# The third column pair of the up stage as seven half-size block products

## The chip, the cores and the metric

The kernel runs on 1 core of a Trainium2 chip, as one launch. The metric is the device time of one execution in microseconds (us). The kernel before was timed three times: 1655.55, 1656.57 and 1657.11 us, so its median is 1656.57 us.

## The reference

One decoder layer over 1024 positions of width 1024 in float32: a mixer (block-sparse attention and mLSTM heads), a cross attention to 256 memory positions, and a gated network, each added to the residual `x`; a last RMSNorm follows. The change lies in the gated network alone:

```
hf = rmsnorm(x, g_ffn[l])
u = causal_dwconv(hf @ w_up[l], ffn_conv_w[l])     # w_up: 1024 x 5632, 3 taps along the positions
a, b = jnp.split(u, 2, axis=-1)                    # 2816 columns each
x = x + (jax.nn.gelu(a, approximate=False) * b) @ w_down[l]
```

## The kernel before, in words

Everything is kept feature by position: partitions are 128 features, the free dimension holds the 1024 positions in two halves of 512. Each float32 product is three fast products: both operands are split into a high part (type fp32r, written by a copy) and a low part (the value minus the high part), and high·high, high·low and low·high are added in PSUM (`product`, L1101 to L1108).

**The up stage** runs over 22 column pairs `p` (`FT`): 128 columns of `a` ("up") and the same 128 of `b` ("gate"). A pair owns four PSUM banks, `4 * (p % 2)` and the three after it, so two pairs alternate. Before this change the first three pairs (`PLAIN = 3`, L46) are made plainly (`plain_tile`, L1628): two tiles, two halves of the positions, eight blocks of the inner dimension, three products: 96 matmuls of 128x512. From pair `PLAIN` on, `seven_products` (L1667) treats the pair as a 2 by 2 block matrix (inner dimension halved, up and gate) against a 2 by 2 block of the activations (inner dimension halved, positions halved) and makes it from seven products `a11·b11, s1·t1, s2·t2, a12·b21, s4·b22, a22·t4, s3·t3` of half the inner dimension: 7 x 4 x 3 = 84 matmuls. The price is sums:

- `t1` to `t4`, differences of activation blocks, are made once, by VectorE before pair 0 (`t_add`, L3085, 8 instructions), and split in pieces: high parts by ScalarE (`t_high`), low parts by VectorE (`t_low`, L3080). `T_SPLITS[4:6]` come in loop turn 1 of both engines, `T_SPLITS[6:]` (`t3`) in turn `PLAIN`.
- `s1` to `s4`, sums of weight blocks, are made for each pair by GpSimd (`sum_operand`, L1012), which also makes all seven low parts (`low_operand`, L1006, L1009); the high parts are ScalarE's (`high_operand`, L2190, L2206). `op_ready` counts finished low parts; TensorE waits for it before each product.
- ScalarE copies products 1 and 2 out of PSUM (`take`, L2183, L2188: `p1_sum`, `p5_sum`) before their banks are used a second time; VectorE adds products up (`second_sum`, L3015; `tile_up`, L3042; `tile_gate`, L3051).

For the plain pairs GpSimd splits the whole weight tile itself, high and low (L913, L918).

**What sets the order.** Each engine runs one list of instructions, written out by hand; they meet only at semaphores. ScalarE's loop over `p` (L2271 to L2313) is, for a pair that is followed by a pair of seven: take product 1 of `p` (when `p` is one of seven); high part `a11` of `p+1`; first convolution tap of the gate of `p-1`; take product 2; high `s1`, `s2` of `p+1`; store `z` of `p-1`, for which it waits until VectorE has multiplied it (`z_made`); high `a12`, `s4` of `p+1`; store `t_new` of `p-1`; first tap of the up tile of `p`; high `a22`; wait for VectorE's taps; Gelu; high `s3`:

```
high_operand(p + 1, "s2")
if p:
    store_z(p - 1)
high_operand(p + 1, "a12")
high_operand(p + 1, "s4")
```

VectorE's loop (L3149 to L3163) is: gate tile of `p-1` (scale by the norm, two taps), `second_sum(p)`, `gated_up(p-1)` (the product `z` at L3065, then `t_new` for the down stage), up tile of `p`. GpSimd's loop over the pairs of seven (L1017 to L1045) is: low `a11`, sums `s1`, `s2`, low `s1`, then sums of down-stage weights where the table `S_AT` (L61) has this pair (L1035; two in each of pairs 5 to 10, one in each of pairs 11 to 20), low `a12`, sum `s4`, low `s2`, `s4`, `a22`, sum `s3`, low `s3`.

`sq` (two buffers) holds the up and gate of pair 0 and lies where `p1_sum`, `p5_sum`, `u_sum` and `v_sum` are later. SyncE loads the weights; the loads of a pair of seven are L709. The down stage reads its weights through eight half slots (`dw_raw`, L533) in the four raw weight buffers.

Of the kernel before, what the change touches and what calls it, by code (L numbers as in the profile page):

```python
# [18 lines left out]
HALF = 512  # L19
# [13 lines left out]
FT = FF // P  # L33
# [9 lines left out]
FIRST = 2  # L43
FIRST_KV = 11 - FIRST + 4 * MH + KT
TILES = FIRST_KV + 4 * KT + 3 * FT
PLAIN = 3  # L46
UP = FIRST_KV + 4 * KT
SEVEN = UP + 2 * PLAIN
DOWN = UP + 2 * FT
# [8 lines left out]
T_SUMS = {2: 0, 4: 1}  # L58
AHEAD = 2
AHEAD_T = 6  # L60
S_AT = [p for p in range(PLAIN + 2, FT - 1) for _ in range(2 if p < PLAIN + 8 else 1)]  # L61
assert len(S_AT) == FT
POOL_LOWS = 7

# [251 lines left out]
def build(nc, x_rows, mem, w_tiles, params, cmp_first, cmp_second, gate_bias, final_gain, out):  # L316
    ctx = ExitStack()
    with ctx:
# [14 lines left out]
        def keep(name, shape, dt=FP32):  # L333
            size = 4
            for s in shape[1:]:
                size *= s
            t = at(name, cursor[0], shape, dt)
            cursor[0] += (size + 31) // 32 * 32
            return t
# [5 lines left out]
        w_raw = [keep(f"w_raw{s}", [P, KT * P]) for s in range(2)]  # L345
# [89 lines left out]
        c = FREE + 20 * KB + 32  # L435
# [73 lines left out]
        def raw_of(p):  # L509

            if p < PLAIN or (p - PLAIN) % 2 == 0:
                return w_raw[1], w_raw[0]
# [17 lines left out]
        z_hi += [part("z_hi4", FREE + 92 * KB, FP32R)[:, :], w_hi[0][:, HALF:]]  # L530
        z_lo += [part("z_lo4", FREE + 94 * KB, FP32R)[:, :], w_lo[0][:, HALF:]]
        W_RING, Z_RING = len(dw_hi), len(z_hi)
        dw_raw = [w_raw[s][:, c:c + HALF] for s in (2, 3, 1, 0) for c in (0, HALF)]  # L533
        half_k = [part(f"h_part{n}", (32 + 2 * n) * KB)[:, :] for n in range(2 * KT)]
        t_part = [half_k[2 * k] for k in range(KT)] + [half_k[2 * k + 1] for k in (4, 5, 6)]
        s_part = [half_k[2 * k + 1] for k in (0, 1, 2, 3, 7)]
# [70 lines left out]

        F1 = SEVEN if PLAIN < FT else DOWN
        t_source = {"t1": (0, slice(0, HALF)), "t3": (0, slice(HALF, SEQ)), "t2": (4, slice(HALF, SEQ)),
# [22 lines left out]
        def _(sp):  # L632
# [78 lines left out]
            def load_s_parts(j):  # L711
                if j < 2:
                    sp.wait_ge(t("t_split").sem, 8)
                else:
                    kept = t(f"s_stored{j % 2}", 16)
                    sp.wait_ge(kept.sem, kept.value())
                k = j % KH
                a, b = ((k, HALF), (KH + k, HALF)) if j < KH else ((k, 0), (k, HALF))
                for c, (tile, col_at) in enumerate((a, b)):
                    slot = t(f"s_loaded{j % 2}", 16)  # L720
                    sp.dma_start(s_new[j % 2][c], w_tiles[FIRST + DOWN + tile, :, col_at:col_at + HALF]).then_inc(
                        slot.sem, slot.up())
# [17 lines left out]

            for p in range(PLAIN, FT):
                if p < PLAIN + 2:
                    sp.wait_ge(weights_split.sem, weights_split.value())
# [5 lines left out]
                for j in range(FT):  # L749
                    if S_AT[j] == p - 1:  # L750
                        sp.wait_ge(t("s_up_made").sem, j + 1)
                        kept = t(f"s_stored{j % 2}", 16)
                        sp.dma_start(s_dram[j // KH, j % KH, :, :], s_new[j % 2][0]).then_inc(kept.sem, kept.up())
                for j in range(FT):
                    if S_AT[j] == p:
                        load_s_parts(j)
# [116 lines left out]
        def _(pool):  # L873
# [143 lines left out]
            for p in range(PLAIN, FT):  # L1017
# [11 lines left out]
                for j in range(FT):  # L1029
                    if S_AT[j] == p:  # L1030
                        slot = t(f"s_loaded{j % 2}", 16)
# [1316 lines left out]
        def _(dve):  # L2348
            t = View()
# [347 lines left out]
            def chained(ins):  # L2697
                ins.then_inc(vector_chain.sem, vector_chain.up())
                dve.wait_ge(vector_chain.sem, vector_chain.value())
# [308 lines left out]
            def after_product(p, k):  # L3008
                prod_done.n = 7 * p + k
                dve.wait_ge(prod_done.sem, prod_done.value())  # L3010

            def bank(p, q):
                return ps[:, 4 * (p % 2) + q, :]

            def second_sum(p):  # L3015

                if PLAIN <= p < FT:
                    dve.wait_ge(t("p1_taken").sem, p - PLAIN + 1)
                    after_product(p, 3)
                    tt(u_sum[:, :], p1_sum[:, :], bank(p, 3), ALU.add).then_inc(u_made.sem, u_made.up())  # L3020
                    dve.wait_ge(u_made.sem, u_made.value())
                    dve.wait_ge(t("p5_taken").sem, p - PLAIN + 1)
                    chained(tt(v_sum[:, :], u_sum[:, :], p5_sum[:, :], ALU.add))
# [125 lines left out]
            for p in range(1, FT + 1):  # L3149
                if p == 1 and PLAIN < FT:  # L3150
                    for name, part in T_SPLITS[2:4]:
                        t_low(name, part)
                tile_gate(p - 1)
                if p == 1 and PLAIN < FT:
                    for name, part in T_SPLITS[4:6]:
                        t_low(name, part)
                if p == PLAIN and PLAIN < FT:
                    for name, part in T_SPLITS[6:]:
                        t_low(name, part)
                second_sum(p)  # L3160
                gated_up(p - 1)
                if p < FT:
                    tile_up(p)  # L3163
# [60 lines left out]
```

## Time and profile before

| | us |
|---|---|
| median of three executions | 1656.57 |
| span of the profiled execution, first to last instruction | 1653.0 |
| what lies around the span (median less span) | 3.57 |
| TensorE busy in the span | 1617.6 |
| VectorE / GpSimd / ScalarE busy in the span | 1204.2 / 873.2 / 725.1 |
| up stage, first to last matmul | about 985 to 1421.9 |

The profiled execution's own time is given only as its span; the rest is put at the difference between the median and the span. Times in rows are us from the start of the span. A busy engine is not always an engine at its full rate: TensorE's matmuls overlap, so the distance between two starts tells more than their lengths.

### The profile page before, as it was taken

What the parts mean: (1) busy time and instruction counts of PE and PEld (TensorE: products, weight loads), DVE (VectorE), ACT (ScalarE), POOL (GpSimd) and SP (SyncE); (2) the same over time, 40 slices, a digit from 0 to 9 for tenths busy, and PEclk for the clock granted to TensorE, in tenths of its full rate; (3) what the DMA queues carried; (4) which work ended last, traced back from release to release, by engine and by line L of the source; (5) the groups of instructions that cost most, each with busy time, mean ns of one, the idle gap of its engine ahead of it and who ended that gap; (6) DMA issues with size and microseconds to landing.
All of it is one profiled execution on the core that took longest, in us unless ns stands there. A gap on an engine that the chain in (4) does not pass through costs nothing.

```text
span 1653.0 us, 22437 instructions
## 1 busy us (share of the span) xinstructions
PE 1617.6 (98%) x8126; PEld 1346.8 (81%) x8126; DVE 1204.2 (73%) x1599; ACT 725.1 (44%) x1389; POOL 873.2 (53%) x676
## 2 busy tenths in 40 slices
PE   7998999999999999999999999999999999999997
PEld 6887888887888888898888878778888888887886
DVE  6765888887788875464555457788887887888955
ACT  5114888885322342253233134344444444533444
POOL 3233555454333334303226343599988878789841
PEclk9999999999999999999999999999999999999999
DMA  5130201110111132242100431345434444874522
GB/s 195 60 131 27 65 27 39 37 42 27 52 64 39 50 117 102 101 154 90 39 26 28 151 115 38 131 166 178 175 134 141 140 145 167 304 282 140 167 82 102
DMA packets 80426, 176.46 MB, mean 107 GB/s; under 512 B 7932, under 2 KB 24508, under 8 KB 80192
## 3 DMA queue, kind: packets, MB, share of 16 engines
q1 hardware_dynamic: 68040, 135.71, 24.1%
q10 hardware_dynamic: 12280, 39.34, 6.3%
q8 instruction: 65, 1.06, 0.3%
q14 instruction: 41, 0.34, 0.1%
HBM read 136.21 MB, written 38.81 MB: 106 GB/s over the span
## 4 chain that ended last, share of the span: by engine, by line
PE 61%; DVE 17%; POOL 10%; ACT 6%; issue 6%; DMA 1%; ACTq 0%; POOLq 0%; DVEq 0%; SPq 0%
PE ps L1104 14%; PE ps L1108 14%; PE ps L1107 14%; DVE x_t L3036 4%; PE ps L1305 4%; POOL sum_s L1015 3%; ACT x_t L2219 2%; PE ps L1327 2%; POOL w_lo L1009 2%; PE ps L1328 2%; DVE x_t L3065 2%; POOL s_new L1035 1%; DVE ps L3028 1%; ACT w_hi L2206 1%; PE ps L1268 1%
## 5 line engine op out<-in xcount | busy, mean ns | idle before, releaser
L1104 PE MATMUL ps<-h_hi,w_hi 128*128 128x512 f32 x1060 | 418.3, 395 | 3.9 <-ACT p_sum L2188 2.3
L1108 PE MATMUL ps<-h_hi,w_lo 128*128 128x512 f32 x1060 | 413.0, 390 | 0.0
L1107 PE MATMUL ps<-h_lo,w_hi 128*128 128x512 f32 x1060 | 412.9, 390 | 0.0
L913 POOL TENSOR_TENSOR w_hi<-w_raw,ones 128x1024 fp32r<-128x1024 f32 x51 | 103.3, 2025 | 493.8 <-PE ps L1104 471.7
L1104 PEld LDWEIGHTS ps<-h_hi,w_hi 128*128 128x128 f32 x1060 | 199.0, 188 | 52.5 <-ACT p_sum L2188 8.7
L1108 PEld LDWEIGHTS ps<-h_hi,w_lo 128*128 128x128 f32 x1060 | 199.0, 188 | 42.3
L1107 PEld LDWEIGHTS ps<-h_lo,w_hi 128*128 128x128 f32 x1060 | 199.2, 188 | 38.5
L952 POOL TENSOR_SCALAR probs<-probs,nsa_inv,gate_sig 128x640 f32<-128x640 f32 (+7 forms) x128 | 100.8, 788 | 128.5 <-DVE nsa_inv L2608 128.3
L3036 DVE SCALAR_TENSOR_TENSOR x_t<-ps,par,x_t 128x1023 f32<-128x1023 f32 x84 | 107.7, 1282 | 72.7 <-ACT x_t L2219 71.2
L918 POOL TENSOR_TENSOR w_lo<-w_raw,w_hi 128x1024 fp32r<-128x1024 f32 x51 | 136.5, 2676 | 3.9
L2391 DVE TENSOR_TENSOR pt_lo<-ps,pt_hi 128x512 fp32r<-128x512 f32 (+6 forms) x148 | 100.4, 683 | 11.9 <-ACT pt_hi L1903 10.2
L2595 DVE TENSOR_REDUCE nsa_shift<-ps 128x1 f32<-128x640 f32 (+7 forms) x128 | 90.1, 704 | 25.4 <-PE ps L1270 11.9
L1903 ACT ACTIVATE pt_hi<-ps 128x512 fp32r<-128x512 f32 (+6 forms) x148 | 87.6, 598 | 33.2 <-PE ps L1305 30.2
L1883 ACT ACTIVATE probs<-ps,nsa_shift 128x640 f32<-128x640 f32 (+7 forms) x128 | 89.4, 699 | 14.1 <-DVE nsa_shift L2595 9.2
L1305 PE MATMUL ps<-ident,probs 128*128 128x128 f32 (+6 forms) x592 | 89.1, 276 | 2.5 <-DVE pt_lo L2391 2.3
L1305 PEld LDWEIGHTS ps<-ident,probs 128*128 128x128 f32 (+6 forms) x592 | 65.9, 136 | 20.1 <-DVE pt_lo L2391 6.1
L1009 POOL TENSOR_TENSOR w_lo<-w_raw,w_hi 128x512 fp32r<-128x512 f32 x38 | 52.4, 1378 | 29.7 <-ACT w_hi L2206 29.7
L2391 DVE TENSOR_TENSOR z_lo<-h_part,z_hi 128x512 fp32r<-128x512 f32 x40 | 58.1, 1465 | 12.9 <-ACT z_hi L2266 12.9
L2883 DVE TENSOR_TENSOR x_t<-ps,x_t 128x1024 f32<-128x1024 f32 x16 | 19.5, 1222 | 63.1 <-PE ps L1108 63.0
L1104 PE MATMUL ps<-z_hi,spare_hi 128*128 128x512 f32 x156 | 61.2, 392 | 1.1 <-DVE z_lo L2391 0.7
L1107 PE MATMUL ps<-z_lo,spare_hi 128*128 128x512 f32 x156 | 60.7, 389 | 0.0
L1108 PE MATMUL ps<-z_hi,spare_lo 128*128 128x512 f32 x156 | 60.7, 389 | 0.0
(415 smaller groups left out, 4027.1 us busy)
## 6 DMA issues: line engine op xcount, KB each, us to landing
w_raw<-in_w_tiles SPq DMA_DIRECT2D x109, 512.0 KB, 3.3
w_raw<-in_w_tiles SPq DMA_DIRECT2D x55, 256.0 KB, 3.2
s_new<-in_w_tiles SPq DMA_DIRECT2D x44, 256.0 KB, 4.0
z_dram<-x_t ACTq DMA_DIRECT2D x21, 512.0 KB, 2.9
b<-z_dram SPq DMA_DIRECT2D x33, 256.0 KB, 3.6
q_st<-q_dram SPq DMA_DIRECT2D x64, 128.0 KB, 2.9
x_dram<-x_t ACTq DMA_DIRECT2D x14, 512.0 KB, 2.8
t_dram<-t_new ACTq DMA_DIRECT2D x22, 256.0 KB, 5.1
```

Source lines behind the costliest of these rows:

```text
L913: pool.tensor_tensor(w_hi[s][:, :], w_raw[s][:, :], ones[:, :].to_broadcast([P, KT * P]), ALU.mult).then_inc(w_hi_made.sem, w_hi_made.up())
L918: pool.tensor_tensor(w_lo[s][:, :], w_raw[s][:, :], w_hi[s][:, :].bitcast(FP32), ALU.subtract).then_inc(weights_split.sem, weights_split.up())
L952: ins = pool.tensor_scalar(row, row, nsa_inv[:, j % 8, br:br + 1], gate_sig[:, i, 3 * h + 1 + br:3 * h + 2 + br], ALU.mult, ALU.mult)
L1104: ins = mm(out_ap, whi, x_hi, start=first, stop=False)
L1107: mm(out_ap, whi, x_lo, start=False, stop=False)
L1108: return mm(out_ap, wlo, x_hi, start=False, stop=last)
L1305: last = transpose(ps[0:width, 4 + k % 2, hd * P:hd * P + P], probs[:, at_p:at_p + width], ident[:, :])
L1883: ins = f(probs[:, P_AT[j]:P_AT[j] + n], ps_flat[:, scores:scores + n], ACT.Exp, bias=nsa_shift[:, j % 8, br:br + 1], accum_out=nsa_sums[: ...
L1903: ins = f(pt_hi[k % 3][0:e, :], bank[0:e, :], ACT.Copy)
L2391: return tt(out_lo, src, hi.bitcast(FP32), ALU.subtract)
L2595: ins = dve.tensor_reduce(nsa_shift[:, j % 8, br:br + 1], ps_flat[:, scores:scores + n], AX.X, ALU.max, negate=True)
L3036: ins = stt(fc[p][i][:, k:SEQ], ps_flat[:, b:b + SEQ - k], conv_f[:, FTAPS - 1 - k, n:n + 1], fc[p][i][:, k:SEQ], ALU.mult, ALU.add)
```

## The change

`PLAIN` becomes 2: pair 2 is made by `seven_products` too, and all that is tied to `PLAIN` (the first pair of seven's operands, the turn in which `t3` is split, the raw buffers of `raw_of`, the first pair of `S_AT`) comes one pair earlier. `S_AT` then starts at pair 4 and has two entries in each of pairs 4 to 8 and one in each of pairs 9 to 20. The first eight loads of the down stage take the raw buffers in another order, since the last two pairs of seven now lie in the other ones. VectorE waits, ahead of the first write of `u_sum`, until pair 0's `z`, which lies in the same place, has been stored.

```diff
-PLAIN = 3
+PLAIN = 2
-S_AT = [p for p in range(PLAIN + 2, FT - 1) for _ in range(2 if p < PLAIN + 8 else 1)]
+S_AT = [p for p in range(PLAIN + 2, FT - 1) for _ in range(2 if p < PLAIN + 7 else 1)]
@@ build
-        dw_raw = [w_raw[s][:, c:c + HALF] for s in (2, 3, 1, 0) for c in (0, HALF)]
+        assert (FT - PLAIN) % 2 == 0
+        dw_raw = [w_raw[s][:, c:c + HALF] for s in (1, 0, 2, 3) for c in (0, HALF)]
@@ second_sum, VectorE
                 if PLAIN <= p < FT:
                     dve.wait_ge(t("p1_taken").sem, p - PLAIN + 1)
+                    if p == PLAIN:
+                        dve.wait_ge(t("z_stored0", 16).sem, 16)
                     after_product(p, 3)
                     tt(u_sum[:, :], p1_sum[:, :], bank(p, 3), ALU.add).then_inc(u_made.sem, u_made.up())
```

## Rows read from the trace of the kernel before

**Rows 1.** The page's busy time of each engine

```profile
PE 1617.6 (98%) x8126; PEld 1346.8 (81%) x8126; DVE 1204.2 (73%) x1599; ACT 725.1 (44%) x1389; POOL 873.2 (53%) x676
```

**Rows 2.** Windows: from:to, length, busy (xcount) PE, PEld, DVE, ACT, POOL, clock, DMA

```profile
1031.86:1053.62 21.76, 21.76 (x98) 18.02 (x97) 18.53 (x14) 7.73 (x10) 10.21 (x6) 1.00 0.42 137
1053.62:1075.37 21.75, 19.71 (x86) 15.61 (x84) 16.09 (x15) 9.91 (x14) 15.81 (x13) 1.00 0.34 121
1075.37:1095.05 19.68, 19.47 (x86) 15.61 (x84) 16.00 (x15) 8.25 (x12) 18.52 (x14) 1.00 0.37 143
1095.05:1212.01 116.96, 116.86 (x506) 93.68 (x504) 97.94 (x93) 49.49 (x72) 107.82 (x78) 1.00 0.50 172
1212.01:1421.70 209.69, 209.69 (x925) 172.62 (x923) 167.69 (x166) 91.71 (x135) 165.70 (x129) 1.00 0.45 150
```

**Rows 3.** Timeline of PE: start, length, instruction, idle before it and releaser

```profile
1063.13 0.50 PE L1104 MATMUL ps<-h_hi,w_hi 128*128 128x512 f32 x1 [1.19 <-ACT p_sum L2188]
...
1192.52 0.39 PE L1104 MATMUL ps<-h_hi,spare_hi 128*128 128x512 f32 x1
...
1421.87 0.40 PE L1104 MATMUL ps<-z_hi,spare_hi 128*128 128x512 f32 x1
```

**Rows 4.** Timeline of ACT and its DMA queue, turns 0 to 3

```profile
1028.10 1.06 ACT L2312 ACTIVATE sq<-sq 128x1024 f32<-128x1024 f32 x1
...
1031.99 2.00 ACT L2177 ACTIVATE t_hi<-x_t 128x1024 fp32r<-128x1024 f32 x2
1040.08 0.33 ACTq L2225 DMA_DIRECT2D z_dram<-sq  x1
...
1046.77 0.62 ACT L2206 ACTIVATE spare_hi<-w_raw 128x512 fp32r<-128x512 f32 x1
...
1052.97 0.63 ACT L2206 ACTIVATE w_hi<-w_raw 128x512 fp32r<-128x512 f32 x1 [0.82 <-DVE x_t L3065]
...
1062.50 0.57 ACT L2188 ACTIVATE p_sum<-ps 128x512 f32<-128x512 f32 x1
...
1074.20 0.63 ACT L2206 ACTIVATE w_hi<-w_raw 128x512 fp32r<-128x512 f32 x1 [5.63 <-DVE x_t L3065]
...
1083.27 0.58 ACT L2188 ACTIVATE p_sum<-ps 128x512 f32<-128x512 f32 x1
```

**Rows 5.** Timeline of DVE ahead of and behind the first multiplication `z`

```profile
1027.44 2.35 DVE L2391 TENSOR_TENSOR t_lo<-x_t,t_hi 128x1024 fp32r<-128x1024 f32 x2
...
1034.64 4.27 DVE L2391 TENSOR_TENSOR t_lo<-x_t,t_hi 128x1024 fp32r<-128x1024 f32 x2
1038.84 1.21 DVE L3065 TENSOR_TENSOR sq<-sq,sq 128x1024 f32<-128x1024 f32 x1
...
1071.13 0.68 DVE L3020 TENSOR_TENSOR u_sum<-p_sum,ps 128x512 f32<-128x512 f32 x1
```

**Rows 6.** Timeline of POOL: last splits of plain tiles, first operands of seven

```profile
1013.33 3.25 POOL L918 TENSOR_TENSOR w_lo<-w_raw,w_hi 128x1024 fp32r<-128x1024 f32 x1
...
1034.30 2.40 POOL L918 TENSOR_TENSOR w_lo<-w_raw,w_hi 128x1024 fp32r<-128x1024 f32 x1
1047.55 1.30 POOL L1009 TENSOR_TENSOR spare_lo<-w_raw,spare_hi 128x512 fp32r<-128x512 f32 x1 [10.85 <-ACT spare_hi L2206]
...
1056.75 1.30 POOL L1009 TENSOR_TENSOR spare_lo<-sum_s,spare_hi 128x512 fp32r<-128x512 f32 x1
...
1090.01 3.97 POOL L1035 TENSOR_TENSOR s_new<-s_new,s_new 128x512 f32<-128x512 f32 x2
```

**Rows 7.** Landing of the transfers issued at L709 and at L2225, in this order

```profile
DMA to landing us min/median/max: 3.1/4.6/8.1
...
DMA to landing us min/median/max: 2.6/2.9/7.6
```

**Rows 8.** Timeline of PE at its very first matmuls

```profile
10.62 0.63 PE L1107 MATMUL ps<-h_lo,wf_hi 128*128 128x512 f32 x1
...
15.74 0.49 PE L1107 MATMUL ps<-h_lo,wf_hi 128*128 128x512 f32 x1
```

## The prediction

> **What bounds the kernel now.** I read first the busy time of each engine: TensorE works 1617.6 of 1653.0 us [rows 1], and one 128x512 matmul less should be one step less on the path. Then the windows, one for each part of the up stage [rows 2]. The last plain pair (1031.86 to 1053.62) has TensorE busy all of its 21.76 us: 96 matmuls, 0.2267 us from start to start. The eleven pairs from 1212.01 to 1421.87 (the end of the stage is the next product's start in [rows 3]) are as dense: 209.86 / 11 = 19.08 us each, 84 matmuls of 0.2271. Two stretches are not. The first pair of seven takes 21.75 us where 19.08 would do, and its window shows TensorE idle for 2.04 us; the timeline of PE gives the wait of its fourth product, 1.19 us for ScalarE's copy at L2188 [rows 3]. And seven pairs after it are long: 19.68 us for pair 4, then 116.96 / 6 = 19.49 us for each of pairs 5 to 10, those in which GpSimd also makes two weight sums of the down stage. So the plain start and the late pairs are bound by TensorE, but the beginning of the seven-product stretch is bound by a ring of ScalarE, VectorE and GpSimd. The reader should see in [rows 4] where this ring stands still: ScalarE's `a12` copies at 1052.97 and 1074.20 wait for VectorE's `z` (L3065), since the store of `z` stands ahead of them in its list.
>
> **What is removed.** Pair 2 has 12 matmuls fewer (96 to 84): 12 x 0.2267 = 2.7 us of TensorE, on the path. That is the whole direct gain; GpSimd's four full-width splits of that pair become eleven half-width instructions, and VectorE gets the adds, both beside TensorE. The table of weight sums has five pairs with two entries instead of six: one pair at 19.08 instead of 19.49, a further 0.4 us.
>
> **What is moved: the first pair of seven starts at 1031.86.** Nothing ahead of it changes on TensorE. I go down the lists of the three other engines with durations of the present trace.
>
> *Loads.* They are released when GpSimd has split pair 1's gate tile, 1013.33 + 3.25 = 1016.58 [rows 6], and land within 8.1 us [rows 7], by 1025.5 with the second issue. ScalarE's `a11` copy now follows pair 0's Gelu. That begins at 1028.10; in the present trace such a copy begins 0.97 us after a Gelu of this length began, and GpSimd's low part 0.78 us after the copy (1046.77, 1047.55) [rows 4, 6]. So low `a11` runs from 1029.85 to 1031.15, in time, and the sums `s1`, `s2` are done at 1033.8. ScalarE's `s1` copy stands behind two `t_high` copies that end at 1033.99; low `s1` then runs from about 1034.6 to 1035.9. TensorE wants it at 1031.86 + 12 x 0.227 = 1034.58: it stands for 1.3 us, and its second product ends at 1038.6.
>
> *The store of z.* `a12` waits for pair 0's `z`. This is the step that decides. VectorE's list up to there is unchanged: it comes to `T_SPLITS[4:6]` at 1034.64 and today needs 4.27 us for what took 2.35 us one turn earlier [rows 5]. GpSimd's L918 of pair 2 runs from 1034.30 to 1036.70 [rows 6]: VectorE's first instruction seems to wait for its end, and 2.14 us after that end `z` begins (1038.84). L918 is gone in the change, but low `s1` is there from 1034.6 to 1035.9. I take `z` to begin at 1035.9 + 2.14 = 1038.05, 0.8 us earlier than now. Bounds: no collision, 1034.64 + 2.27 = 1036.9; collision as today, 1038.84.
>
> The Trainium skill ("SBUF — State Buffer", "Who interferes with whom") says that a VectorE instruction with two SBUF inputs and a GpSimd instruction that reads SBUF lock each other out, the second waiting for the whole of the first. The trace agrees with it: 1036.70 + 2.14 is exactly 1038.84. A plain reading of the 4.27 us as this instruction's own length would give the later bound and 0.8 us more in the end.
>
> *From z to the copy of product 1.* The store is issued 1.24 us after `z` begins and `a12` 0.38 us after that (1040.08; 1052.59 to 1052.97 has the same step): 1039.65. From an `a12` copy to `take` of the next pair's first product there are 9.53 us the first time (1052.97 to 1062.50) and 9.07 us the second (1074.20 to 1083.27) [rows 4]: between them lie low `a12`, sum `s4`, high `s4`, the first tap of the up tile, VectorE's taps, Gelu, high `s3`, none of them on TensorE. With 9.3 us the copy of product 1 of pair 2 begins at 1048.95, where today that of pair 3 begins at 1062.50. The ring starts 13.5 us earlier than it does now, while TensorE starts it 21.76 us earlier. The bounds of `z` and of the 9.3 us make this 14.9 and 12.5.
>
> *What TensorE does meanwhile.* The third product (`s2`) needs GpSimd's fourth low part: 5.08 us from the `a12` copy to the end of L1009 at 1056.75 + 1.30 [rows 4, 6], less 0.4 us for a collision with `t_new` there: 1044.4. That is 5.8 us of idling after 1038.6. It ends at 1047.1 and the fourth product waits until 1049.6, 2.5 us; the fifth waits 1.1 us for `p5_sum`. Sum: 1.3 + 5.8 + 2.5 + 1.1 = 10.7 us, and pair 2 ends at 1031.86 + 19.08 + 10.7 = 1061.7. The other way round: from the first `take` on, everything repeats today's sequence one pair index lower and 13.5 us earlier, so pair 3 begins at 1075.37 - 13.5 = 1061.9. The two agree; I go on with the second.
>
> **The sum.** Today pair 10 begins at 1192.52 [rows 3], after pair 4 and five pairs with two weight sums. The changed kernel has come as far when pair 9 begins, at 1192.5 - 13.5 = 1179.0. Then 13 pairs of 19.08 us remain: 1427.1, against 1421.9 now. The change costs 5.2 us; with the bounds of the shift, 3.8 to 6.2. Nothing in the down stage reads the clock time of the up stage: its first loads hang on the last pairs' counts as before, and the new order of `dw_raw` only follows the raw buffers. The span becomes 1653.0 + 5.2 = 1658.2; with 3.57 us around it (median less span) the predicted time is 1661.8.
>
> **Edits at nothing.** The new wait of VectorE for `z_stored0` stands ahead of `u_sum` of pair 2, which by the shift runs at 1071.13 - 13.5 = 1057.6 [rows 5]. The store is issued at 1039.3 and landed after 7.6 us at most [rows 7], 1046.9: cover 10.7 us; behind the wait would stand `u_sum`, for which the seventh product waits. GpSimd's two weight sums (3.97 us [rows 6]) come into pair 4 instead of pair 5, at the same place in the ring as before. `t3` is split 13.5 us earlier, and the loads of weights into its old places still wait for it.
>
> **The rivals.**
> 1. *TensorE falls to half its clock in the 5.8 us gap and stays there.* In the first matmuls of the kernel the starts are 0.427 us apart (10.62 to 15.74, 12 steps) where they are 0.227 later, after 10 us without a matmul [rows 8]. The granted clock reads 1.00 in all windows, and no idle stretch inside the stage was longer than 1.2 us, so the trace does not show what 5.8 us do. If only the third product runs at the low level, it takes 12 x 0.427 = 5.1 us instead of 2.7, ends at 1049.5, and the cost lies inside the 2.5 us wait: near nothing. If it stayed low for the rest of pair 2, five products at 0.427 us take 5 x 5.1 us from 1044.4: 1070.0 instead of 1061.9, of which the five pairs at 19.49 give back 5 x 0.4 = 2.1 and the absorbed waits of pair 3 some 0.5. That leaves 5.5 us: 1667.3. The Trainium skill ("TensorE: Matmul & The Clock Gate", "Part 1: The HAM clock gate") has the half rate as the state of an idle array and the full rate as the reward of sustained work; it speaks for a fall here, not for one that stays.
> 2. *The ring is quicker than in my reading* by two microseconds or more (`z` free of collisions, quick GpSimd instructions): shift of 15.5, cost 3.2 us or less, centre 1659.0. For it: GpSimd has less to do before 1034; against: the 14.9 bound.
> 3. *Not slower: TensorE stays the bound because the ring keeps up.* Then 12 matmuls and one long pair are saved, 2.7 + 0.4 us: 1653.5. The place is ScalarE's `a12` behind the store of `z`. It decides at a shift of 13.5 + 5.2 = 18.7 us, that is, if the `a12` copy came at 1034.5 instead of 1039.65. TensorE's 98% busy speaks for it; but VectorE's taps of pair 0 end only at 1034.7, and `z` needs them, so it takes an error in my reading of the lists.
>
> **How the numbers follow.** Forecast 0.70, rival 1 0.08, rival 2 0.14, rival 3 0.08. A change under 0.2% (3.3 us) can't be told from none here. Slower (above 1659.9): the forecast but for 0.02, and rival 1: 0.76. Same: rival 2, 0.03 of rival 3 and the 0.02: 0.19. Faster: 0.05. The range, 1658.5 to 1666.0, holds the forecast's bounds (1660.4 to 1662.8), a microsecond of scatter, most of rival 2 and the milder half of rival 1.
>
> **What would show it.** TensorE has 8126 - 12 matmuls. In the window of pair 2 it idles some 10.7 us in four pieces, the longest near 5.8 us, ahead of the product with `t2`; pair 3 begins near 1062, the down stage near 1427. ScalarE's first `w_hi` copy of the stretch waits for VectorE's `z` and begins near 1039.7; five, not six, pairs of 19.5 us follow. I am wrong if pair 2 shows less than 6 us of idling, if the pairs behind it are not as long as today's, or if the matmuls behind the gap run at 0.43 us for more than the third product.

## The result, and the profile after

The change makes the kernel slower: 1660.90 us (median of 7, 1659.48 to 1662.51) against 1656.57 us (median of 7), recorded ratio 1.0029 with an interval of 1.0020 to 1.0038 (the two medians alone give 1.0026). The profiled execution has a span of 1658.2 us and took 1659.99 us.

The windows of the changed kernel, with the columns of [rows 2]; the first is the new pair of seven, the second the pair after it, the third the five pairs with two weight sums, the fourth the thirteen others:

```profile
1031.93:1061.49 29.56, 22.63 (x85) 17.47 (x84) 23.12 (x20) 13.69 (x20) 19.29 (x15) 0.88 0.27 91
1061.49:1081.22 19.73, 19.48 (x85) 15.61 (x84) 16.05 (x15) 8.24 (x12) 18.57 (x14) 1.00 0.39 145
1081.22:1178.76 97.54, 97.46 (x422) 78.06 (x420) 81.67 (x78) 41.22 (x60) 89.57 (x65) 1.00 0.50 168
1178.76:1426.45 247.69, 247.69 (x1093) 204.21 (x1092) 198.36 (x196) 108.16 (x159) 197.22 (x153) 1.00 0.45 149
```

Pair 2 takes 29.56 us where it took 21.76 as a plain pair: 2.7 us of matmuls are gone and 10.5 us have come, beyond the 19.05 us that the 84 matmuls of a late pair take. The pairs with two sums are still 97.54 / 5 = 19.51 us, the rest 247.69 / 13 = 19.05. The down stage begins at 1426.45, 4.6 us later than in [rows 3].

Where the 10.5 us lie, in TensorE's timeline (start, length, and in brackets the idle time with what ended it; `...` stands for rows left out):

```profile
1034.42 0.39 PE L1109 MATMUL ps<-h_hi,spare_lo 128*128 128x512 f32 x1
1037.18 0.47 PE L1105 MATMUL ps<-t_hi,spare_hi 128*128 128x512 f32 x1 [2.37 <-POOL spare_lo L1010]
...
1039.79 0.39 PE L1109 MATMUL ps<-t_hi,spare_lo 128*128 128x512 f32 x1
1044.33 0.77 PE L1105 MATMUL ps<-t_hi,spare_hi 128*128 128x512 f32 x1 [4.15 <-POOL spare_lo L1010]
1044.90 0.63 PE L1108 MATMUL ps<-t_lo,spare_hi 128*128 128x512 f32 x1
...
1049.59 0.63 PE L1105 MATMUL ps<-h_hi,w_hi 128*128 128x512 f32 x1
1050.02 0.46 PE L1108 MATMUL ps<-h_lo,w_hi 128*128 128x512 f32 x1
...
1053.20 0.50 PE L1105 MATMUL ps<-h_hi,w_hi 128*128 128x512 f32 x1 [0.41 <-ACT p_sum L2189]
```

The two long waits are for GpSimd's low parts. Together with the 0.41 us ahead of the fifth product they are the 6.9 us in which TensorE is idle (29.56 less 22.63 busy). Counted by starts, the second product comes 2.5 us and the third 4.4 us late; the third then takes 5.3 us to the start of the fourth where 12 starts take 2.7, and the fifth comes 0.9 us late: 2.5 + 4.4 + 2.5 + 0.9 = 10.3. Behind the second wait the starts are 0.43 us apart, and the window of that stretch has the granted clock at half (1.2 GHz) and then back:

```profile
1044.30:1050.00 5.70, 5.67 (x13) 4.42 (x14) 3.71 (x3) 3.55 (x7) 4.71 (x4) 0.50 0.03 11
1050.00:1053.00 3.00, 2.79 (x12) 1.95 (x10) 2.16 (x2) 3.00 (x4) 2.92 (x4) 0.97 0.60 193
```

ScalarE's timeline, which answers to [rows 4] (store of `z`, copy `a12`, `take` of product 1, `take` of the next pair), and VectorE's, which answers to [rows 5]:

```profile
1039.28 0.33 ACTq L2226 DMA_DIRECT2D z_dram<-sq  x1
1039.65 0.63 ACT L2207 ACTIVATE w_hi<-w_raw 128x512 fp32r<-128x512 f32 x1 [4.58 <-DVE sq L3068]
...
1048.66 0.58 ACT L2189 ACTIVATE p_sum<-ps 128x512 f32<-128x512 f32 x1
...
1069.44 0.57 ACT L2189 ACTIVATE p_sum<-ps 128x512 f32<-128x512 f32 x1
```

```profile
1006.33 14.05 DVE L3097 TENSOR_TENSOR x_t<-x_t 128x1024 f32<-128x1024 f32 x8 [0.27 <-ACT x_t L2172]
...
1034.70 3.42 DVE L2392 TENSOR_TENSOR t_lo<-x_t,t_hi 128x1024 fp32r<-128x1024 f32 x2
1038.04 1.21 DVE L3068 TENSOR_TENSOR sq<-sq,sq 128x1024 f32<-128x1024 f32 x1
...
1057.30 0.67 DVE L3023 TENSOR_TENSOR u_sum<-p_sum,ps 128x512 f32<-128x512 f32 x1
```

### The profile page after: what moved, and what is told of

Read it like the earlier page. It is cut to its first block, busy times and chain, and to the rows that moved or that the text cites. A ratio compares the mean times of both kernels' runs of the same rounds, so it can differ in the third digit from the quotient of the medians.

```text
span 1658.2 us, 22431 instructions
## 1 busy us (share of the span) xinstructions
PE 1617.7 (98%) x8114; PEld 1346.5 (81%) x8114; DVE 1209.6 (73%) x1606; ACT 729.0 (44%) x1398; POOL 875.7 (53%) x683
## 4 chain that ended last, share of the span: by engine, by line
PE 59%; DVE 15%; POOL 10%; issue 7%; ACT 6%; DMA 2%; ACTq 0%; SPq 0%; POOLq 0%; DVEq 0%
PE ps L1105 14%; PE ps L1109 13%; PE ps L1108 13%; DVE x_t L3039 4%; PE ps L1306 4%; ACT x_t L2220 2%; POOL sum_s L1016 2%; PE ps L1328 2%; POOL w_lo L1010 2%; PE ps L1329 2%; DVE x_t L3068 2%; POOL w_lo L1066 2%; ACT w_hi L2207 1%; DVE ps L3031 1%; POOL s_new L1036 1%
## 5 line engine op out<-in xcount | busy, mean ns | idle before, releaser
L1105 PE MATMUL ps<-h_hi,w_hi 128*128 128x512 f32 x1040 | 410.2, 394 | 2.3 <-DVE late_q L2633 1.1
L1109 PE MATMUL ps<-h_hi,w_lo 128*128 128x512 f32 x1040 | 405.3, 390 | 0.0
L1108 PE MATMUL ps<-h_lo,w_hi 128*128 128x512 f32 x1040 | 405.1, 390 | 0.0
L914 POOL TENSOR_TENSOR w_hi<-w_raw,ones 128x1024 fp32r<-128x1024 f32 x49 | 98.3, 2007 | 483.7 <-PE ps L1105 462.1
L1105 PEld LDWEIGHTS ps<-h_hi,w_hi 128*128 128x128 f32 x1040 | 195.4, 188 | 48.9 <-ACT p_sum L2189 6.0
L1109 PEld LDWEIGHTS ps<-h_hi,w_lo 128*128 128x128 f32 x1040 | 195.3, 188 | 41.4
L919 POOL TENSOR_TENSOR w_lo<-w_raw,w_hi 128x1024 fp32r<-128x1024 f32 x49 | 131.6, 2686 | 3.8
L2392 DVE TENSOR_TENSOR pt_lo<-ps,pt_hi 128x512 fp32r<-128x512 f32 (+6 forms) x148 | 100.3, 683 | 12.0 <-ACT pt_hi L1904 10.3
L1105 PE MATMUL ps<-t_hi,spare_hi 128*128 128x512 f32 x160 | 63.4, 396 | 6.5 <-POOL spare_lo L1010 6.5
L2884 DVE TENSOR_TENSOR x_t<-ps,x_t 128x1024 f32<-128x1024 f32 x16 | 19.5, 1222 | 63.1 <-PE ps L1109 63.1
L1109 PE MATMUL ps<-t_hi,spare_lo 128*128 128x512 f32 x160 | 63.2, 395 | 0.0
L1108 PE MATMUL ps<-t_lo,spare_hi 128*128 128x512 f32 x160 | 63.2, 395 | 0.0
```

What stands on the lines that cost most here:

```text
L914: pool.tensor_tensor(w_hi[s][:, :], w_raw[s][:, :], ones[:, :].to_broadcast([P, KT * P]), ALU.mult).then_inc(w_hi_made.sem, w_hi_made.up())
L919: pool.tensor_tensor(w_lo[s][:, :], w_raw[s][:, :], w_hi[s][:, :].bitcast(FP32), ALU.subtract).then_inc(weights_split.sem, weights_split.up())
L1105: ins = mm(out_ap, whi, x_hi, start=first, stop=False)
L1108: mm(out_ap, whi, x_lo, start=False, stop=False)
L1109: return mm(out_ap, wlo, x_hi, start=False, stop=last)
L2392: return tt(out_lo, src, hi.bitcast(FP32), ALU.subtract)
```

## The experiments

My theory at the outset: the ring of ScalarE, VectorE and GpSimd can't start a pair earlier, because VectorE comes to pair 0's `z` only at 1038, and ScalarE's `a12` stands behind the store of it. The rivals: the loss is the half clock; or ScalarE's and GpSimd's lists, or the loads, are late by themselves; or seven products don't pay. The edits below are shortened; words behind `#` are mine.

Single executions of one kernel scatter by some 3 us. In the traces of all these kernels pair 1 ends between 1031.9 and 1033.3, and what lies behind the first matmul of the down stage takes 229.8 to 233.0 us, so I compare single traces by a length inside them: from the end of pair 1's matmuls to the first matmul of the down stage, "the stage" below. "z" and "take" are the starts of pair 0's multiplication and of the first copy of product 1, counted from the same point. For kernels with three or four plain pairs the point is the first pair of seven less 21.76 us for each plain pair from pair 2 on.

| kernel | plain pairs | z | take | first pair of seven | stage |
|---|---|---|---|---|---|
| before | 3 | 6.98 | 30.64 | 21.75 | 390.0 |
| changed | 2 | 6.11 | 16.73 | 29.56 | 394.5 |
| a12_first | 2 | 6.11 | 16.59 | 29.42 | 394.4 |
| busy_gap | 2 | 6.10 | 16.79 | 29.62 | 394.7 |
| short_adds | 2 | 2.12 | 12.77 | 25.62 | 390.5 |
| lows_two | 2 | 6.46 | 18.17 | 30.99 | 396.0 |
| lows_three | 3 | 7.63 | 31.29 | 22.82 | 390.7 |
| scalar_highs | 3 | 6.17 | 29.83 | 20.90 | 389.6 |
| plain_four | 4 | 6.99 | 47.55 | 19.04 | 388.6 |
| lows_four | 4 | 7.63 | 47.55 | 19.04 | 388.5 |

**a12_first**: the copies ahead of the store, in turn 1.

```diff
-                if p:
+                if p and p != PLAIN - 1:
                     store_z(p - 1)
                 high_operand(p + 1, "a12")
                 high_operand(p + 1, "s4")
+                if p and p == PLAIN - 1:
+                    store_z(p - 1)
```

> The changed kernel, with one swap in ScalarE's list in turn 1 alone: the copies a12 and s4 of pair 2 stand ahead of the store of pair 0's z, not behind it. My theory (ScalarE's list holds the ring back: a12 waits for VectorE's z): the a12 copy moves from 1039.65 to about 1035.1, TensorE's third product from 1044.3 to about 1041.4, the first tap of pair 1's up tile from 1043.4 to 1041.2 (then VectorE's scaling at 1041.1 releases it), and the copy of product 1 from 1048.66 to about 1046.4. Pair 3 begins near 1059.3 instead of 1061.5, and the whole is 2.2 us faster than the changed kernel: span 1656.0. Rival A (VectorE's load alone sets the ring, wherever the copy stands): the copy moves, product 1 is taken at 1048.7 as before, span 1658.2. Rival B (the half clock is what costs): the shorter gap keeps the clock, matmuls after it run at 0.227, and the gain is more than 2.5 us.

Measured: 1660.97 us, ratio to the kernel before 1.0026 (1.0016 to 1.0037), span 1659.6. The copy did move, to 1035.28, and the third product began 1.05 us earlier in its pair, but then the fourth waited 1.29 us for the copy of product 1: nothing came of it. VectorE and GpSimd in this kernel, merged timelines:

```profile
1037.30 2.27 POOL L1010 TENSOR_TENSOR w_lo<-w_raw,w_hi 128x512 fp32r<-128x512 f32 x1
1039.53 2.24 POOL L1016 TENSOR_TENSOR sum_s<-w_raw,sum_s 128x512 f32<-128x512 f32 x1
```

```profile
1038.34 2.31 DVE L3070 TENSOR_TENSOR sq<-sq,sq 128x1024 f32<-128x1024 f32 x1
1040.68 1.63 DVE L3083 TENSOR_TENSOR t_new<-sq 128x512 f32<-128x512 f32 x1
1042.24 1.22 DVE L3033 TENSOR_TENSOR ps<-ps,r_bc 128x1024 f32<-128x1024 f32 x1
```

GpSimd's instructions, 1.26 us before, are now 2.2 us, and VectorE's `z` and `t_new` take 3.94 instead of 1.90: now that they run side by side they wait for each other. VectorE's next scaling ends at 1043.5, and with it the first tap comes at 1043.55, 0.1 us from where it was. So the order in ScalarE's list was not the cause by itself: without it the collision of VectorE and GpSimd brings the same time. My theory falls in this point; what stays is rival A's part of it, VectorE's own list.

**busy_gap**: 21 more matmuls behind the second product.

```diff
+                if p == PLAIN:
+                    half_product(p, 1, "s1", "t1", 2, silent=True)   # as before, but counts nothing
+                    for k in range(7):                               # into bank 3, which product 3 overwrites
+                        ins = product(ps[:, 3, :], w, hi[:, k % 4, :], lo[:, k % 4, :], k == 0, k == 6)
+                    ins.then_inc(prod_done.sem, prod_done.up())
```

> The changed kernel with 21 more matmuls (4.8 us at 0.227) of pair 2 between its second and third product, into the bank that the third then overwrites; they fill the 4.5 us gap. They do nothing for the output. My theory: the half clock seen from 1044.3 to 1050.0 lies inside the wait for ScalarE's copy of product 1 and costs nothing. So the third product runs at 0.227 from about 1044.9, the fourth still begins near 1050, pair 3 near 1061.5, span 1658.2 within 0.4. Rival (the half clock costs what it takes, 12 x 0.2 us): the span falls by 1 to 2.4 us.

Measured: 1660.66 us, ratio 1.0026 (1.0017 to 1.0036), span 1657.3, stage 394.7. The window of pair 2 has the full clock:

```profile
1032.26:1061.88 29.62, 24.67 (x106) 19.48 (x105) 23.12 (x20) 13.68 (x20) 19.39 (x15) 1.00 0.27 93
```

TensorE's timeline in it:

```profile
1047.60 0.39 PE L1109 MATMUL ps<-t_hi,spare_lo 128*128 128x512 f32 x1
1049.68 0.50 PE L1105 MATMUL ps<-h_hi,w_hi 128*128 128x512 f32 x1 [1.69 <-ACT p_sum L2198]
```

The fourth product waits all the same, 1.69 us, now for ScalarE alone: 29.62 us against 29.56, so the half clock cost nothing. In the changed kernel the slow third product held the fourth back by some 0.3 us (the copy had ended at 1049.24, the product began at 1049.59), and the fifth product's wait, 0.41 us there and 0.89 here, took that up.

**short_adds**: VectorE's list shortened ahead of the stage.

```diff
                     dve.wait_ge(t("t_made").sem, t("t_made").value())
+                if name in ("t2", "t4"):
+                    dst, a, b = dst[:, :, 0:8], a[:, :, 0:8], b[:, :, 0:8]
                 tt(dst, a, b, ALU.subtract).then_inc(t("t_made").sem, t("t_made").up())
```

> The changed kernel with VectorE's four adds for t2 and t4 cut to 8 of 512 columns; it leaves out most of these two differences, so its time alone is of interest. My theory (what makes the change slow is that VectorE's preparation, 14.05 us of adds ahead of pair 0's first tile, is due one pair earlier): VectorE is 7.5 to 8 us earlier from there on, pair 0's z begins near 1030.3 instead of 1038.0, the copy of product 1 near 1041 instead of 1048.66, pair 2 idles some 2 to 3 us instead of 10.5, and with no pair longer than in the changed kernel the span is 7.5 to 8 us shorter, near 1650.4: the change would then bring its 2.7 us against the kernel before. Rival A (ScalarE's and GpSimd's own lists or the loads for the new pair hold it back): pair 2 still idles over 7 us and the span stays above 1654. Rival B (the loss is the clock): no product at 0.43 us and the span falls only by as much as the clock took, under 2.5 us.

Measured: 1656.19 us, ratio 1.0007 (0.9998 to 1.0017), span 1655.1. The adds took 10.03 us instead of 14.05, not 6.5: the first two short ones took 4.15 us together, beside GpSimd's splits of pair 1's gate tile.

```profile
1012.99 4.15 DVE L3099 TENSOR_TENSOR x_t<-x_t 128x16 f32<-128x16 f32 x2
```

```profile
1012.04 2.60 POOL L914 TENSOR_TENSOR w_hi<-w_raw,ones 128x1024 fp32r<-128x1024 f32 x1 [8.35 <-PE ps L1105]
1014.72 2.39 POOL L919 TENSOR_TENSOR w_lo<-w_raw,w_hi 128x1024 fp32r<-128x1024 f32 x1
```

So the dose was half of what I meant, and the response was exact: z 3.99 us earlier, take 3.96, first pair of seven 3.94 shorter, stage 4.0 shorter. My figures for the time and the span were missed with the dose, and rival A's bound (a span above 1654) was met by the letter; its cause, lists of ScalarE and GpSimd that are late by themselves, doesn't give a shift of one for one. Rival B falls: the half clock came here too, from the sixth matmul of the third product (1042.96), and the pair still got 3.94 us shorter. So the end of VectorE's preparation sets the loss. What the run doesn't separate is VectorE's own list from what hangs on it: ScalarE's copy of `s1` and GpSimd's low parts came 4.0 us earlier as well.

**lows_two, lows_three, lows_four**: low parts of `t1`, `t2` on GpSimd.

```diff
-            split_pairs((F1 - UP) // 2 - 1)
+            split_pairs(1)
+            t_low_aside(0); t_low_aside(1)     # pool.tensor_tensor(lo, t_raw, hi, subtract)
+            if PLAIN > 2: split_tile(1)
+            t_low_aside(2); t_low_aside(3)
+            if PLAIN > 2: split_tile(0)
+            if PLAIN > 3: split_pairs(PLAIN - 3)
@@ vector
-                for name, part in T_SPLITS[:2]: t_low(name, part)
-                    for name, part in T_SPLITS[2:4]: t_low(name, part)
```

> The changed kernel with the low parts of t1 and t2 (four instructions) made by GpSimd, which stands idle from 1016.6 to 1029.9, instead of VectorE. Nothing is left out. My theory (each us by which VectorE comes earlier to pair 0's z shortens the stage by as much): VectorE is rid of 4.6 us and loses up to 2.4 of it by adds that wait behind GpSimd's new instructions; from pair 2's first matmul to the down stage 390 to 392.3 us instead of 394.5, span 1653.7 to 1656. Rival (GpSimd's list is as tight as VectorE's there, its a11 low part comes late): pair 2 starts late or stands as long as before, span over 1657.5.

> The kernel before (three plain pairs) with the low parts of t1 and t2 made by GpSimd, two behind pair 1's gate tile and two behind pair 2's up tile. Nothing is left out. My theory: the ring gets a lead of 2 to 4.6 us over its present start; the 2.7 and 0.6 us that pairs 3 and 4 stand go, and what is left of the lead hides some of the six long pairs: stage shorter by 2.5 to 5 us, span 1648 to 1650.5, and the fastest of all so far. Rival (pair 3's waits have nothing to do with VectorE's start): span 1653.

> Four plain pairs with the same move as in lows_three. My theory: plain_four has lead enough already for its first four pairs, more lead hides more of the long pairs: 0 to 1.5 us less than plain_four's 1652.3, span 1650.8 to 1652.3, so that three plain pairs are now the better number by about 2 us, the 2.7 us of the matmuls less what is not hidden. Rival (a lead isn't kept, the long pairs cost 0.43 each): span 1652.3 exactly as in plain_four.

Measured: 1661.28 us (1.0036, 1.0023 to 1.0050), 1656.87 (1.0007, 0.9998 to 1.0016) and 1654.53 (0.9992, 0.9983 to 1.0002); spans 1661.5, 1655.1, 1653.0. The move won nothing, and the trace of lows_two says why: VectorE's adds grew by 4.0 us where its list had lost 4.7, and GpSimd's two instructions took 6.71 us.

```profile
1007.48 18.06 DVE L3117 TENSOR_TENSOR x_t<-x_t 128x1024 f32<-128x1024 f32 x8 [0.27 <-ACT x_t L2190]
```

```profile
1017.75 6.71 POOL L1007 TENSOR_TENSOR t_lo<-x_t,t_hi 128x1024 fp32r<-128x1024 f32 x2
1028.85 4.76 POOL L1007 TENSOR_TENSOR t_lo<-x_t,t_hi 128x1024 fp32r<-128x1024 f32 x2 [4.40 <-ACT t_hi L2197]
```

In lows_two GpSimd also came late to `a11`, and pair 2 began 1.9 us late, as the rival had it. But the rule held where I had not meant to test it: in lows_three z came 0.65 us later than before, take 0.65 and the end of the stage 0.7. In lows_four z came 0.65 us later than in plain_four too, but take and stage did not move (47.55, and 388.5 against 388.6): with a fourth plain pair the ring has a lead, and a late VectorE costs nothing.

**scalar_highs**: one GpSimd instruction less, by ScalarE, for each gate tile of pairs 1 and 2; three plain pairs.

```diff
+            def gate_high(p):                  # scalar, where it stands idle
+                f(w_hi[0][:, :], w_raw[0][:, :], ACT.Copy).then_inc(t("ln_step").sem, 1)
@@ gpsimd
-            split_pairs((F1 - UP) // 2 - 1)
+            for n in range(1, PLAIN):
+                split_tile(1)
+                low_after_scalar(n)
```

> The kernel before (three plain pairs) with the high parts of the gate tiles of pairs 1 and 2 copied by ScalarE (1.1 us each, where it stands idle) and no longer multiplied by GpSimd (1.9 to 2.7 us each). Nothing is left out. My theory: VectorE's adds wait for one GpSimd instruction less, 12 to 12.5 us instead of 14.05; the t_lo pair at 1034.6, less what it comes earlier, takes some 3.2 instead of 4.27; VectorE reaches pair 0's z 2 to 3 us earlier, and the 3.3 us that pairs 3 and 4 stand fall by as much: from pair 2's first matmul to the down stage 387.3 to 388.3 us instead of 390.0, span 1650.4 to 1651.2. It would be the fastest kernel of the study by 1 us. Rival A (pair 3's waits are not VectorE's doing): 390.0, span 1653.0. Rival B (GpSimd's low part, no longer behind its own high part, meets another of VectorE's instructions, as when t1 and t2 were moved): VectorE's start moves by less than 1 us and the stage is 389.3 or longer.

Measured: 1655.56 us, ratio 0.9995 (0.9986 to 1.0004), span 1653.7. The adds fell to 12.53 us, but in turn 1 ScalarE's copy had to wait for TensorE until 1033.67 and VectorE for ScalarE's next, so z came only 0.8 us earlier; take 0.8, first pair of seven 0.85 shorter. Pairs 9 and 17 were 0.3 us longer than their neighbours, from a cause that stays open, and 0.5 us is left in the stage, where I had expected 1.7 to 2.7. Of VectorE's 2 to 3 us a third came; rival B's bound held, not its reason.

**plain_four**: one plain pair more than before.

```diff
-PLAIN = 2
+PLAIN = 4
-S_AT = [... for _ in range(2 if p < PLAIN + 7 else 1)]
+S_AT = [... for _ in range(2 if p < PLAIN + 9 else 1)]
```

> The changed kernel with four plain pairs instead of two, one more than before the change; the table of weight sums starts at pair 6, with two in each of pairs 6 to 12. It undoes the change and goes one step beyond it. My theory: the ring is in time when it starts 21.8 us later, so the 12 matmuls a pair are worth their 2.7 us. Against the kernel before: 2.7 more for the matmuls, 0.4 for a seventh long pair, 2.0 less since the first pair of seven no longer stands, some 1.5 more in the second, whose turn holds the t3 split: 2 to 3 us slower than before, span near 1655.5, and 2.7 faster than the changed kernel. So the optimum of the number lies at three. Rival (each pair made by sevens costs more than it brings, wherever it is): faster than before.

Measured: 1655.53 us, ratio 0.9994 (0.9985 to 1.0004), span 1652.3: level with the kernel before, where I had expected 2 to 3 us more. Its windows from the first pair of seven, four pairs, five pairs, and the rest:

```profile
1075.47:1151.63 76.16, 76.16 (x337) 63.08 (x336) 62.35 (x58) 33.24 (x48) 65.74 (x47) 1.00 0.44 153
1151.63:1248.92 97.29, 97.21 (x422) 78.06 (x420) 81.43 (x77) 41.22 (x60) 89.32 (x65) 1.00 0.48 162
1248.92:1420.50 171.58, 171.58 (x758) 141.85 (x756) 136.87 (x136) 75.29 (x111) 134.43 (x105) 1.00 0.49 158
```

Four pairs at 19.04, two of them with two sums. The ring has a lead here: product 1 of pair 5 is taken from 1100.62 to 1101.20, 1.5 us before TensorE starts the fourth product (1102.67), and the lead pays for the `t3` turn and for the first long pairs. In excess of 19.05 us a pair it loses 2.0 us; the kernel before loses 2.7 + 0.6 + 2.6 = 5.9. That is 3.9 more, the 2.7 us of the matmuls and 1.2 over, most of the 1.4 that separate the stages, 390.0 and 388.6. The rival (a pair made by sevens costs more than it brings, wherever it is) holds for the third pair alone, by these 1.4 us; from the fourth on such a pair takes 19.04 to 19.5 us against a plain one's 21.76.

**sums_later, spread_after, spread_before, spread_four**: where GpSimd's weight sums stand.

```diff
-                (block of S_AT sums behind low_operand("s1", ...))
+                (the same block ahead of low_operand("s3", ...))          # sums_later
-S_AT = [... range(2 if p < PLAIN + 7 else 1)]
+S_AT = [... range(2 if p in (6, 8, 10, 12, 14) else 1)]                   # spread_after; others alike
```

> The changed kernel with GpSimd's sums of down-stage weights moved from behind low s1 to behind sum s3, where GpSimd stands 0.9 us for ScalarE's copy. My theory (pairs 4 to 8 are 19.5 us long because the ring with GpSimd's 3.97 us is longer than TensorE's 84 matmuls): the ring shrinks by 0.9 us to 18.6 and TensorE's 19.06 is the bound, pairs 4 to 8 take 19.06 to 19.1, the span falls by 5 x 0.43 = 2.1 us to 1656.1. Rival (the long pairs come from the transfers of the sums, or of TensorE's own waits): they stay at 19.5, span 1658.2.

> The changed kernel with the same 22 down-stage weight sums, but the pairs with two of them at 6, 8, 10, 12 and 14 instead of 4 to 8. My theory (a pair with two sums is 19.5 us long in the ring and one with one sum is shorter than TensorE's 19.06, so a lone long one is made up): all pairs from 5 on take 19.04 to 19.15, the span falls by 1.5 to 2.1 us, to 1656.1 to 1656.7. Rival (a pair with two sums costs 0.43 us wherever it is): span 1658.2.

> The kernel before with two sums in pairs 7, 9, 11, 13, 15 and 17 instead of 5 to 10. My theory: its six long pairs lose their 0.43 us each, 2 to 2.6 us faster than before, span 1650.4 to 1651.0. Rival (the cost goes with the sums): span 1653.0.

> Four plain pairs (as in plain_four, span 1652.3) with two sums in pairs 7, 9, 11, 13, 15, 17 and 19 instead of 6 to 12. My theory: the 2.1 us by which its pairs 8 to 12 exceed 19.04 go, span 1650.2 to 1650.6, level with spread_before or a little faster. Rival (with a lead of the ring the sums are hidden in part already, and the rest is something else): over 1651.5.

Measured, in this order: 1658.95 us (1.0016, 1.0007 to 1.0026), 1660.93 (1.0031, 1.0019 to 1.0044), 1655.97 (1.0003, 0.9993 to 1.0012) and 1654.59 (0.9994, 0.9984 to 1.0004). The spreading failed: a lone pair with two sums takes 19.40 to 19.56 us too, the stage stays at 394.5, 390.0 and 388.4. The pairs between are TensorE's 19.05 and give the ring no lead back; only the lead from the start hides a long pair, as in spread_four, where the first two cost nothing and the third 0.3. The rival was right: 0.43 us each, wherever they are. sums_later made two of the long pairs 19.04, one 19.35 and three (one of them with a single sum) 19.64 to 19.67. VectorE's `z` took 2.20 us there, but it takes that in the changed kernel's pairs too, while its add at L3026 took 1.7 us instead of 1.1; which of these meetings with GpSimd makes the pair long is not shown. Its stage is 394.2, 0.3 us below the changed kernel's. Its median is 2.0 us below, and in its trace the difference lies behind the stage, where it took 229.8 us, the least of all traces, against 231.75; whether that is the edit or scatter stays open.

Nothing here beats the kernel before by more than can be told: the four with intervals below or around it (plain_four, spread_four, lows_four, scalar_highs) reach 1.0002 to 1.0004 at their upper ends.

## Why the prediction was right

The forecast was 1661.8 us in a range of 1658.5 to 1666.0, and 1660.90 was measured. Point by point, as it was put and as the trace has it:

- *2.7 us saved by 12 matmuls*: x8114 against x8126, and the thirteen last pairs at 19.05. Right.
- *The first operands in time, `s1` late*: low `a11` 1029.90 (1029.85 said), low `s1` from 1034.70. It took 2.33 us, since VectorE got in first, so the first wait was 2.5 us instead of 1.3; the second was shorter by about as much (4.4 instead of 5.8, and the third product began at 1044.33, 1044.4 said). Only the split between them was wrong.
- *z at 1038.05*: 1038.04, but not by the order of things that was put. I had VectorE wait for the end of low `s1`. In the trace VectorE's first low part of `t4` runs from 1034.70 unhindered (1.22 us), GpSimd's low `s1` stands behind it, and VectorE's second (2.28 us from 1035.83) stands behind low `s1`:

```profile
1034.70 2.33 POOL L1010 TENSOR_TENSOR spare_lo<-sum_s,spare_hi 128x512 fp32r<-128x512 f32 x1 [0.85 <-ACT spare_hi L2207]
```

  In either order VectorE waits for one GpSimd instruction of some 1.2 us, so the sum is the same; that it was met to 0.01 us is luck. Nor was "exactly 1038.84" a test of the lock, since the 2.14 us had been taken from the same two times.
- *a12 at 1039.65*: 1039.65. *take at 1048.95*: 1048.66, since from a12 to take it was 9.01 us, below the two rows I had averaged. *Pair 3 at 1061.9*: 1061.49.
- *Five long pairs, then 13 of 19.08*: pair 9 at 1178.76 (1179.0 said); the thirteen took 19.05 each, and the down stage began at 1426.45 (1427.1 said). So the down stage comes 4.6 us later than before where 5.2 was said.
- *The half clock, if it comes, lies inside the next wait*: it came, for 13 matmuls, and busy_gap shows that it cost nothing. So there were not four idle pieces but three, 6.9 us in sum: the slow third product filled the fourth. One of the 13 matmuls belongs to the fourth product, which by the letter was a sign of being wrong; it cost nothing either.
- *A cost of 5.2 us*: this is where the 0.9 us between 1661.8 and 1660.90 lie. The medians differ by 4.3 us, the starts of the down stage by 4.6: the step from `a12` to take was put 0.3 us too long and the thirteen late pairs 0.4 us in sum. The 3.57 us around the span have no part in it, though they are too large (all executions that are listed with their spans have 1.7 to 2.1 us): span and rest add up to the median before whatever their shares. That the span came out as forecast, 1658.2, is luck: behind the stage the changed kernel's trace has 0.6 us more than the trace before (231.75 and 231.13), which lies within the scatter and makes up for the 0.6 by which the stage's cost had been put too high.
- *The decisive place, "ScalarE's `a12` behind the store of `z`"*: half wrong. a12_first took it away and nothing changed. The wait was there, but behind it stands VectorE's list, and all that GpSimd does earlier costs VectorE the same. What moves the result is the end of VectorE's preparation: short_adds and lows_three have it at one for one, in both directions, and scalar_highs for the first pair of seven (0.8 us and 0.85), all with two or three plain pairs. Rival 3 had a slip besides: its shift of 18.7 us is where the change costs nothing, and its 1653.5 us would need 3.1 us more.
- The edits at nothing were nothing: the store of `z` was issued at 1039.28 and landed 2.6 us later, and `u_sum` came at 1057.30.

## What to carry to other kernels

A cheaper way of computing that needs preparation on another engine is worth its saving only from the point at which that preparation is done; look up when the preparing engine arrives, take the sequence that the profile shows behind the first user, and shift it: here that gave the starts of pairs 3 and 9 to 0.4 us and that of the down stage to 0.7. Reordering or moving work between VectorE and GpSimd gained nothing as long as both read SBUF at once; a move has to be priced with the instructions it will run beside. And the lead that the helper engines had at the start was spent and in no run earned back, since TensorE and the ring take nearly the same time for a pair; so one more plain pair at the front, which asks little of the helpers, paid for itself within the stage (388.6 against 390.0 us), though the whole times can't be told apart.

## What the runs showed of the hardware

- VectorE and GpSimd, each with SBUF operands, stretch each other by whole instructions: an add of 16 columns took about 2 us beside a GpSimd instruction of 2.4 to 2.6 us, and eight adds that take 14.05 us took 18.06 when GpSimd had two more instructions in that time. The Trainium skill ("SBUF — State Buffer", "Who interferes with whom") has this as an exclusive lock held for the whole instruction, and the trace agrees; I had used it for one collision and forgotten it for the moves that I tried.
- After 4.5 us between two matmul starts the granted clock was 0.50 and 13 matmuls ran 0.43 us apart, until 1050.0; after 2.8 us between starts in the same pair they ran at 0.23. In short_adds 3.2 us lay between two starts, the five matmuls behind it still ran at 0.23 to 0.31, and the clock was 0.50 only from the sixth on, for 3.2 us: it fell while TensorE was at work again.
- The execution time is the span and 1.7 to 2.1 us, in all executions that are listed with their spans.
